# Keys and values of a differential attention's projection as seven products of halves over 768 tokens

## The chip, the cores and the metric

One Trainium2 chip; the kernel runs on one of its cores. The metric is the device time of the whole kernel in microseconds. All tensors are float32.

## What is computed

The reference is two transformer blocks over a sequence of 512 tokens of width 1024. The second block has, beside an RWKV mixer, a differential attention with four heads of twice 64 columns. Its projection takes the normed and modulated tokens and a normed context of 256 tokens:

```
DIFF_QK = DIFF_HEADS * 2 * DIFF_HEAD      # 4 * 2 * 64 = 512
DIFF_V  = DIFF_HEADS * 2 * DIFF_HEAD      # 512
# w_in_2: 1024 x 3232; columns 1696 to 2208 are q, to 2720 are k, to 3232 are v
# q = a @ Wq                (512 tokens), scaled by 64 ** -0.5
# k = [ctx; a] @ Wk         (256 + 512 = 768 tokens)
# v = [ctx; a] @ Wv         (768 tokens)
# q, and k of the 512 tokens, then get the axial rotary step:
#   x * cos + rot(x) * sin, per head of 64 columns
# lam = exp(lam_q1 . lam_k1) - exp(lam_q2 . lam_k2) + LAM_INIT
```

## The kernel before, in words

The program is a list of phases. Each engine runs its own list of instructions, and semaphores order them; at the end of a phase every engine waits for the others. Weights come in tiles of 1024 x 256 (1 MB) through a ring of four slots. The sync engine (SP) issues the loads in order; the load into a used slot waits until both halves of the tile that lay there are done (`half_done`).

The phase that changes is `diff_projection` (line 2129). Six tiles hold q (two), k (two) and v (two). `load_columns` in its `sync` issues them; the sixth waits for the second tile, that is for the last q block. Only behind it, in the same queue, stand the DMAs that count up `k.rope_in` to 16 * 6: the table with rotation matrix, cosine and sine (`const_rope`, 576 KB), a 640 KB piece of weights for a later phase, and the four small lambda vectors.

TensorE works through twelve halves in order (`halves`). A q half is one block of 128 features over the 512 tokens, 8 matmuls of 512 columns (`block_feature`, line 509), accumulated in one bank; the first of them is `Lead.block` (line 534), which starts while the norm is still writing. A k half is 8 matmuls of 256 columns (context, `C`) and 8 of 512 (tokens, `A`). A v half takes the tokens as stationary operand: three tiles of 128 tokens, each 8 matmuls of 256 columns (`block_token`, line 542). The banks go round in three pairs. Behind the first k half TensorE waits for `rope_in`; then one or two rotations are done behind each half: a matmul with the rotation matrix into bank 6 or 7, in turn (line 2190). Rotation n waits until the rope n-2 is finished (`roped`).

VectorE copies or scales each finished half out of PSUM (lines 2197 to 2203) and, behind a rotation, makes three linked operations of 128x512: bank times sine (line 2214), block times cosine (2215), their sum (2216). Each waits for the one before. ScalarE has only one small exponential.

Two phases of the first block already compute projections as seven products (`class Seven`, line 1280, `class Unit`, line 1396): the weight tile of 1024 x 256 and the input are both cut into quarters, and seven products of quarters, in the order `SEVEN_ORDER = (1, 2, 6, 5, 7, 4, 3)`, each into its own bank, replace eight. VectorE makes four differences of the input quarters once (`input_sums`, line 1360), four of the weights for each tile (`weight_sums`, lines 1370 to 1373, and `last_sum`, line 1379, which overwrites a quarter and therefore waits for product 2), and seven additions out of the banks (`add`, line 1393: c11, u2, v2, u3, c22, c21, c12). ScalarE copies product 1 (line 1354). A unit is either by feature (weights stationary, line 1344) or by token (tokens stationary, line 1341). There, an input is one tensor of 512 tokens, and each quarter is 256 tokens wide.

Of the kernel before, what the change touches and what calls it, by code (L numbers as in the profile page):

```python
# [20 lines left out]
P = 128  # L21
D = 1024
KD = D // P
S = 512
# [777 lines left out]
def input_projection_a(k, aside, lead):  # L802
# [6 lines left out]
    T = view(M, A_K, 4, 4, N2)  # L809
    w = k.a["w_in_a"][0].rearrange("(c p) n -> p c n", p=P)  # L810
# [10 lines left out]
    units = [Unit(2, A, T, first, feature(U, 4))]  # L821
    units += [Unit(3 + c, A, T, first, token(c), True) for c in range(3)] + [Unit(6, A, T, first, feature(QM, 0))]
# [457 lines left out]
class Seven:  # L1280
# [4 lines left out]
    def __init__(self, k, t0, units, scratch, copies):  # L1285
        self.t0, self.units, self.base = t0, units, k.sevens
        k.sevens += len(units)
        self.product, self.sum, self.copied, self.added, self.inputs = (k.seven[x] for x in SEVEN_SIGNALS)
        self.S, self.CP = view(k.M, scratch, 2, 2, 512), view(k.M, copies, 3, N2)
        self.half_done, self.k = k.half_done, k  # L1290
# [27 lines left out]
    def bank(self, p):  # L1318
        return self.k.bank[SEVEN_ORDER.index(p)][:, 0:N2]

    def multiply(self, pe, u, p):
# [13 lines left out]
        B11, B12, B21, B22 = unit.x  # L1335
        T1, T2, T3, T4 = unit.turned
# [19 lines left out]
    def input_sums(self, dve, u):  # L1356
        unit = self.units[u]
        B11, B12, B21, B22 = unit.x
        T1, T2, T3, T4 = unit.turned
        self.k.dve.link(dve.tensor_tensor(T1, B12, B11, ALU.subtract))  # L1360
        self.k.dve.link(dve.tensor_tensor(T2, B22, T1, ALU.subtract))
        dve.tensor_tensor(T3, B22, B12, ALU.subtract)
        dve.tensor_tensor(T4, B21, T2, ALU.subtract).then_inc(self.inputs, 1)
# [17 lines left out]
    def add(self, dve, u, c):  # L1381
# [3 lines left out]
        flat = (lambda x: x.rearrange("p (t f) -> p t f", t=2)) if unit.by_token else (lambda x: x)  # L1385
# [10 lines left out]
class Unit:  # L1396


    def __init__(self, tile, x, turned, inputs, out, by_token=False):
        self.tile, self.inputs, self.out, self.by_token = tile, inputs, out, by_token  # L1400
        self.x = (x[:, 0:4, 0:N2], x[:, 0:4, N2:S], x[:, 4:8, 0:N2], x[:, 4:8, N2:S])
        self.turned = [turned[:, n, :, :] for n in range(4)]


def input_projection_b(k, lead):
# [7 lines left out]
    TB, TA = view(M, A_MIX, 4, 4, N2), view(M, A_SCR + 2 * S, 4, 4, N2)  # L1413
# [13 lines left out]
    units = [Unit(2, B, TB, first + 1, feature(K, 4))]  # L1427
    units += [Unit(3 + c, B, TB, first + 1, token(c), True) for c in range(3)]
    units += [Unit(7 + c, A, TA, first + 2, feature(Q, 2 * c)) for c in range(3)] + [Unit(10, A, TA, first + 2, feature(QM, 0))]
# [699 lines left out]
def diff_projection(k, lead):  # L2129
# [9 lines left out]
    halves = [("q", b) for b in range(4)] + [("k", b) for b in range(4)] + [("v", c, t) for c in range(2) for t in range(2)]  # L2139
# [5 lines left out]
    turned, dots, exps, roped = k.sem("rotated"), k.sem("lam_dots"), k.sem("lam_exps"), k.sem("roped")  # L2145
    blocks = [Q[:, n, :] for n in range(4)] + [K[:, n, NC_CTX:] for n in range(4)]
    k.lam = lam[:, 3:4]
    pair = lambda h: h if h < 4 else (h - 4) % 3
    turned_at = {4: (0,), 5: (1,), 6: (2,), 7: (3,), 8: (4, 5), 9: (6,), 10: (7,)}
    tok = lambda t: (lambda q: C[:, q, t * P:(t + 1) * P]) if t < 2 else (lambda q: A[:, q, (t - 2) * P:(t - 1) * P])  # L2150
# [10 lines left out]
    def last_user(h):  # L2161
        return max(g for g in range(h) if pair(g) == pair(h))

    def tensor(k, pe):
        for h, half in enumerate(halves):
            if h % 2 == 0:
                wt = k.pe_stream.take(KD, 256)
            if h >= 4:
                pe.wait_ge(read, last_user(h) + 1)
            two = [k.bank[2 * pair(h)], k.bank[2 * pair(h) + 1]]  # L2170
            if h == 0:
                lead.block(k, pe, two[0], wt, lambda q: A[:, q, :])
                continue
            if half[0] == "v":
                for n in range(3):
                    dst = two[n // 2][:, (n % 2) * 256:(n % 2 + 1) * 256]
                    mm = block_token(pe, dst, tok(3 * half[2] + n), wt, KD)
            else:
                c0 = (half[1] % 2) * P
                if half[0] == "k":  # L2180
                    block_feature(pe, two[1][:, :NC_CTX], wt, c0, P, lambda q: C[:, q, :], KD)
                mm = block_feature(pe, two[0], wt, c0, P, lambda q: A[:, q, :], KD)
            mm.then_inc(k.half_done, 1)
            if h == 4:
                pe.wait_ge(k.rope_in, 16 * 6)
            for n in turned_at.get(h, ()):
                pe.wait_ge(read, 4 if n < 4 else n + 1)
                if n >= 2:
                    pe.wait_ge(roped, n - 1)
                pe.matmul(k.bank[6 + n % 2], rot, blocks[n], start=True, stop=True).then_inc(turned, 1)  # L2190

    def vector(k, dve):
        for h, half in enumerate(halves):
            dve.wait_ge(k.half_done, 2 * t0 + h + 1)
            o = 1024 * pair(h)
            if half[0] == "q":
                ins = dve.tensor_scalar(Q[:, half[1], :], k.psum[:, o:o + S], HEAD ** -0.5, None, ALU.mult)
            elif half[0] == "k":
                dve.tensor_copy(K[:, half[1], NC_CTX:], k.psum[:, o:o + S])
                ins = dve.tensor_copy(K[:, half[1], :NC_CTX], k.psum[:, o + S:o + S + NC_CTX])  # L2200
            else:
                _, c, t = half
                ins = dve.tensor_copy(V[:, 3 * t:3 * t + 3, c * 256:(c + 1) * 256],
                                      k.psum[:, o:o + 768].rearrange("p (a b) -> p a b", a=3))
            ins.then_inc(read, 1)
            if h == 3:
                dve.wait_ge(k.rope_in, 16 * 6)
                for n in range(2):
                    k.dve.link(dve.tensor_tensor(prod[:, n, :], L[:, 2 * n, :], L[:, 2 * n + 1, :], ALU.mult))
                dve.tensor_reduce(lam[:, 0:2], prod, AX_X, ALU.add).then_inc(dots, 1)  # L2210
            for n in turned_at.get(h, ()):

                dve.wait_ge(turned, n + 1)
                k.dve.link(dve.tensor_tensor(T[:, n, :], k.bank[6 + n % 2], sin, ALU.mult))
                k.dve.link(dve.tensor_tensor(blocks[n], blocks[n], cos, ALU.mult))
                dve.tensor_tensor(blocks[n], blocks[n], T[:, n, :], ALU.add).then_inc(roped, 1)
# [1255 lines left out]
```

## Time and profile before

| what | value |
|---|---|
| kernel, median of 3 runs | 2633.59 us (2629.1 to 2636.01) |
| profiled execution: span | 2625.4 us |
| TensorE busy | 2481.6 us, 95% of the span |
| VectorE busy | 1344.9 us, 51% |
| ScalarE busy | 513.1 us, 20% |
| the phase's stage, first q block to last v half | about 1425 to 1545 us of the span |

The profile is of one execution, and its span runs from the first to the last instruction; the profile gives no total of its own beside the span. The three times of the table's first row are whole executions and hold what lies around the span as well. The chain that ended last follows the work back from the last instruction; a line's share in it is what that line holds of the time. A row of the timeline has start, duration, engine, line, operation, shapes and count; in brackets stands the idle time of the engine before it and what released it. The granted clock of TensorE (PEclk) has two levels here, 1.00 (2.4 GHz) and 0.50 (1.2 GHz), and stretches give their mean.

### The profile page before, as it was taken

The numbers are of one execution on the slowest core, as the hardware profiler recorded it, in microseconds if no ns is written. First come the engines' busy times: TensorE is split into PE (matmuls) and PEld (weight loads), VectorE is DVE, ScalarE is ACT, GpSimd is POOL, SyncE is SP. The second block draws the span as 40 slices with busy tenths as digits, with TensorE's granted clock in tenths as the row PEclk, the third lists the DMA queues.
The fourth block names the chain that finished last, engine by engine and source line by source line (L and its number), as shares of the span: only waits on it lengthen the run. The fifth ranks groups of instructions, "written<-read, shape, count | busy, mean of one in ns | idle before, by whom it ended". The sixth has DMA issues, their size and how long they took to land.

```text
span 2625.4 us, 45306 instructions
## 1 busy us (share of the span) xinstructions
PE 2481.6 (95%) x19512; PEld 1930.4 (74%) x19512; DVE 1344.9 (51%) x2582; ACT 513.1 (20%) x1033; POOL 127.6 (5%) x106
## 2 busy tenths in 40 slices
PE   8989999999999999999998999999889898999997
PEld 5945888888586547888886564557888846888786
DVE  5635555533444426555434245465666437777533
ACT  2122100100102421010001024223434212212100
POOL 0000000000000000000000000002322200000000
PEclk9988999999999999999999989999999998999998
DMA  5323222233222013232234210300000033222232
GB/s 168 121 80 128 96 66 97 77 89 108 64 66 65 1 61 103 94 97 84 69 89 134 80 32 1 102 16 3 4 4 4 4 113 113 89 73 97 57 84 68
DMA packets 221166, 190.28 MB, mean 72 GB/s; under 512 B 8727, under 2 KB 219064, under 8 KB 220968
## 3 DMA queue, kind: packets, MB, share of 16 engines
q1 hardware_dynamic: 220674, 187.29, 23.0%
q8 instruction: 155, 2.54, 0.4%
q14 instruction: 43, 0.35, 0.0%
q10 hardware_dynamic: 294, 0.09, 0.0%
HBM read 185.25 MB, written 2.10 MB: 71 GB/s over the span
## 4 chain that ended last, share of the span: by engine, by line
PE 87%; DVE 6%; ACT 2%; issue 1%; SPq 1%; POOL 1%; DMA 1%; DVEq 0%; POOLq 0%; ACTq 0%
PE psum L1630 31%; PE psum L1840 15%; PE psum L512 8%; PE psum L2700 6%; PE psum L1130 4%; PE psum L1344 3%; PE psum L1341 3%; PE psum L3255 2%; PE psum L542 2%; PE psum L1066 1%; PE psum L2251 1%; PE psum L2707 1%; PE psum L2269 1%; PE psum L1109 1%; PE psum L325 1%
## 5 line engine op out<-in xcount | busy, mean ns | idle before, releaser
L1630 PE MATMUL psum<-sbuf 128*128 128x256 f32 x3696 | 804.6, 381 | 3.5 <-DVE sbuf L476 1.9
L1630 PEld LDWEIGHTS psum<-sbuf 128*128 128x128 f32 x3696 | 707.6, 192 | 100.3 <-issue 4.3
L1840 PE MATMUL psum<-sbuf 128*128 128x256 f32 x1848 | 405.2, 383 | 11.1 <-DVE sbuf L1858 5.5
L1840 PEld LDWEIGHTS psum<-sbuf 128*128 128x128 f32 x1848 | 354.4, 192 | 61.6 <-DVE sbuf L1858 6.3
L1714 DVE TENSOR_TENSOR sbuf<-sbuf,psum 128x256 f32<-128x256 f32 x462 | 177.8, 417 | 200.3 <-PE psum L1630 199.0
L512 PE MATMUL psum<-sbuf 128*128 128x512 f32 (+3 forms) x688 | 250.0, 522 | 4.3 <-DVEq L617 4.0
L2700 PE MATMUL psum<-sbuf 64*64 64x64 f32 (+1 forms) x5952 | 209.0, 224 | 31.7 <-DVE sbuf L3092 10.2
L2700 PEld LDWEIGHTS psum<-sbuf 64*64 64x64 f32 x5952 | 194.8, 137 | 43.5 <-issue 23.0
L512 PEld LDWEIGHTS psum<-sbuf 128*128 128x128 f32 (+2 forms) x688 | 130.4, 191 | 115.6 <-issue 103.0
L1876 DVE TENSOR_TENSOR sbuf<-sbuf,psum 128x256 f32<-128x256 f32 x84 | 34.2, 419 | 231.9 <-PE psum L1840 231.5
L427 POOL TENSOR_TENSOR sbuf<-sbuf 128x512 f32<-128x512 f32 x30 | 37.8, 1278 | 1922.5 <-DVE sbuf L413 1922.3
L1130 PE MATMUL psum<-sbuf 128*128 128x512 f32 x256 | 117.0, 607 | 0.0
L1650 ACT ACTIVATE sbuf<-sbuf 128x512 f32<-128x512 f32 x44 | 27.7, 630 | 399.7 <-DVE sbuf L1714 399.7
L3157 POOL TENSOR_TENSOR sbuf<-sbuf 128x512 f32<-128x512 f32 x60 | 74.9, 1272 | 558.6 <-DVE sbuf L3081 528.2
L1130 PEld LDWEIGHTS psum<-sbuf 128*128 128x128 f32 x256 | 48.1, 195 | 53.0 <-issue 53.0
L1700 DVE TENSOR_TENSOR sbuf<-sbuf 128x512 f32<-128x512 f32 x66 | 44.5, 690 | 81.1 <-PE psum L1630 67.1
L1344 PE MATMUL psum<-sbuf 128*128 128x256 f32 x392 | 85.4, 380 | 0.0
L1344 PEld LDWEIGHTS psum<-sbuf 128*128 128x128 f32 x392 | 74.4, 190 | 11.1 <-issue 1.3
L1178 DVE TENSOR_REDUCE sbuf<-psum 128x1 f32<-128x256 f32 (+3 forms) x80 | 36.8, 460 | 87.6 <-PE psum L1066 51.8
L3092 DVE TENSOR_TENSOR sbuf<-sbuf,psum 128x256 f32<-128x256 f32 x120 | 47.5, 403 | 62.4 <-PE psum L2700 62.0
L1341 PEld LDWEIGHTS psum<-sbuf 128*128 128x128 f32 x672 | 75.4, 192 | 0.1
L1341 PE MATMUL psum<-sbuf 128*128 128x128 f32 x672 | 75.4, 275 | 0.0
(283 smaller groups left out, 2670.7 us busy)
## 6 DMA issues: line engine op xcount, KB each, us to landing
sbuf<-in_w_mod_dram SPq DMA_DIRECT2D x24, 1024.0 KB, 5.2
sbuf<-in_w_ffn_gate_dram SPq DMA_DIRECT2D x22, 1024.0 KB, 5.5
sbuf<-in_w_ffn_up_dram SPq DMA_DIRECT2D x22, 1024.0 KB, 7.6
sbuf<-in_w_ffn_down_dram SPq DMA_DIRECT2D x32, 704.0 KB, 5.9
sbuf<-in_w_up_dram SPq DMA_DIRECT2D x22, 1024.0 KB, 7.3
sbuf<-in_w_out_dram SPq DMA_DIRECT2D x12, 1024.0 KB, 7.5
sbuf<-in_w_in_dram SPq DMA_DIRECT2D x12, 1024.0 KB, 5.4
sbuf<-in_w_down_dram SPq DMA_DIRECT2D x16, 704.0 KB, 5.8
```

The lines of the kernel that those rows point to most:

```text
L512: mm = pe.matmul(bank, w[:, q, c0:c0 + m], rhs(k0 + q), start=start and q == 0, stop=stop and q == kc - 1)
L542: mm = pe.matmul(bank, act_chunk(q), w[:, q, :], start=q == 0, stop=q == kc - 1)
L1130: mm = pe.matmul(bank_of(b), tiles[b // 2][:, q, (b % 2) * P:(b % 2) * P + P], MIX[:, q, :], start=q == 0, stop=q == KD - 1)
L1341: mm = pe.matmul(self.bank(p)[:, t * P:(t + 1) * P], x[:, q, t * P:(t + 1) * P], w[:, q, :], start=q == 0, stop=q == 3)
L1344: mm = pe.matmul(self.bank(p), w[:, q, :], x[:, q, :], start=q == 0, stop=q == 3)
L1630: mm = pe.matmul(bank, w[:, q, :], rhs[:, q, :], start=q == 0, stop=q == 3)
L1714: dve.tensor_tensor(out, base, bank_of(u, p, t), ALU.add).then_inc(s["added"], 1)
L1840: mm = pe.matmul(bank_of(g, p), wt[:, q, :], rhs_of[p][:, q, :], start=q == 0, stop=q == UNITS - 1)
L2700: mm = pe.matmul(out[h], lhsT[h], rhs[h], start=start, stop=stop)
L3092: dve.tensor_tensor(y, y, k.bank[d][:, 256:512], ALU.subtract).then_inc(sems["xy"], 1)
L3157: pool.tensor_tensor(split(LOFF[lv]), split(GB[g % 2][:, :, 0, :]), both_level(lv), ALU.mult).then_inc(sems["loff"], 1)
L3255: mm = pe.matmul(block_bank(b), tiles[b // 2][:, q, (b % 2) * P:(b % 2 + 1) * P], MIX[:, q, :], start=q == order(b)[0], stop=q == order(b) ...
```

## The change

Only k and v of `diff_projection` are computed in another way. The q blocks stay as they were, though each now has its own bank (0, 2, 4, 6). Then four units of seven products follow: two by feature for k, two by token for v, each over all 768 tokens of context and tokens together. A quarter of the input is 512 features by 384 tokens; the first half of the tokens is made of 256 of `C` and 128 of `A`, the second lies in `A` alone. So the classes take a list of tensors: a product with an own half as moving operand has as many pieces as tensors it spans. The four differences of the inputs lie in space that is free in this phase. All rotations use bank 7, and rotation n waits for rope n-1. The wait for `rope_in` stands between the q blocks and the units. The list of the sync engine is not changed. In the two phases of the first block only the form of the arguments changes.

```diff
 class Seven:
-    def __init__(self, k, t0, units, scratch, copies):
+    def __init__(self, k, t0, units, scratch, copies, width=S // 2):
...
-        x = {1: B11, 2: B21, 6: T2, 5: T1, 7: T3, 4: T4, 3: B22}[p]
         if unit.by_token:
-            for t in range(2):
+            for t, x in enumerate(unit.token_tiles(p)):
                 for q in range(4):
-                    mm = pe.matmul(self.bank(p)[:, t * P:(t + 1) * P], x[:, q, t * P:(t + 1) * P], w[:, q, :], start=q == 0, stop=q == 3)
+                    mm = pe.matmul(self.bank(p)[:, t * P:(t + 1) * P], x[:, q, :], w[:, q, :], start=q == 0, stop=q == 3)
         else:
-            for q in range(4):
-                mm = pe.matmul(self.bank(p), w[:, q, :], x[:, q, :], start=q == 0, stop=q == 3)
+            for c0, c1, x in unit.moving(p):
+                for q in range(4):
+                    mm = pe.matmul(self.bank(p)[:, c0:c1], w[:, q, :], x[:, q, :], start=q == 0, stop=q == 3)
...
 def diff_projection(k, lead):
+    units = [Unit(2 + c, [C, A], turned, first, feature(2 * c)) for c in range(2)]
+    units += [Unit(4 + c, [C, A], turned, first, token(c), True) for c in range(2)]
+    seven = Seven(k, t0, units, A_MIX + KD * 160, D_PT + 8 * S, HALF_ALL)
+    q_bank = lambda h: k.bank[2 * h]
+    turned_at = {0: (0, 1, 2, 3), 1: (), 2: (4, 5), 3: (6, 7)}
...
+    def rotate(k, pe, n):
+        pe.wait_ge(read, 4)
+        if n >= 4:
+            seven.wait_added(pe, n // 2 - 2, "c12")
+        if n >= 1:
+            pe.wait_ge(roped, n)
+        pe.matmul(k.bank[7], rot, blocks[n], start=True, stop=True).then_inc(rotated, 1)
...
     def tensor(k, pe):
+        for h in range(4):
...
+        pe.wait_ge(k.rope_in, 16 * 6)
+        for u in range(len(units)):
+            for n, p in enumerate(SEVEN_ORDER):
+                if u == 0 and n % 2 == 0:
+                    pe.wait_ge(read, n // 2 + 1)
+                seven.multiply(pe, u, p)
+                if n < len(turned_at[u]):
+                    rotate(k, pe, turned_at[u][n])
+            k.pe_stream.n += 1
...
     def vector(k, dve):
+        def rope(n):
+            dve.wait_ge(rotated, n + 1)
+            k.dve.link(dve.tensor_tensor(T[:, n, :], k.bank[7], sin, ALU.mult))
+            k.dve.link(dve.tensor_tensor(blocks[n], blocks[n], cos, ALU.mult))
+            dve.tensor_tensor(blocks[n], blocks[n], T[:, n, :], ALU.add).then_inc(roped, 1)
+
+        seven.input_sums(dve, 0)
+        seven.weight_sums(dve, 0)
+        for h in range(4):
             dve.wait_ge(k.half_done, 2 * t0 + h + 1)
...
+            dve.tensor_scalar(Q[:, h, :], q_bank(h), HEAD ** -0.5, None, ALU.mult).then_inc(read, 1)
+        dve.wait_ge(k.rope_in, 16 * 6)
...
+        for u in range(len(units)):
+            ropes = list(turned_at[u])
+            seven.last_sum(dve, u)
+            for c in ("c11", "u2", "v2"):
+                seven.add(dve, u, c)
+                if ropes:
+                    rope(ropes.pop(0))
+            if u + 1 < len(units):
+                seven.weight_sums(dve, u + 1)
+            for c in ("u3", "c22", "c21", "c12"):
+                if ropes:
+                    rope(ropes.pop(0))
+                seven.add(dve, u, c)
...
     def scalar(k, act):
         act.wait_ge(dots, 1)
         act.activation(lam[:, 0:2], lam[:, 0:2], ACT.Exp).then_inc(exps, 1)
+        for u in range(len(units)):
+            seven.copy(act, u)
```

## Rows read from the trace of the kernel before

**Rows 1.** The page: span, busy time, chain by engine, one group of loads.

```profile
span 2625.4 us, 45306 instructions
...
PE 2481.6 (95%) x19512; PEld 1930.4 (74%) x19512; DVE 1344.9 (51%) x2582; ACT 513.1 (20%) x1033; POOL 127.6 (5%) x106
...
PE 87%; DVE 6%; ACT 2%; issue 1%; SPq 1%; POOL 1%; DMA 1%; DVEq 0%; POOLq 0%; ACTq 0%
...
L1341 PEld LDWEIGHTS psum<-sbuf 128*128 128x128 f32 x672 | 75.4, 192 | 0.1
```

**Rows 2.** Timeline of TensorE over the stage: start us, duration us, what, count.

```profile
1434.31 31.08 PE L512 MATMUL psum<-sbuf 128*128 128x512 f32 x80
1465.82 1.13 PE L2190 MATMUL psum<-sbuf 128*128 128x512 f32 x2 [0.43 <-DMA sbuf<-in_lam_k_dram]
...
1477.11 1.02 PE L2190 MATMUL psum<-sbuf 128*128 128x512 f32 x2
1477.96 10.48 PE L512 MATMUL psum<-sbuf 128*128 128x256 f32 x32
1488.28 1.02 PE L2190 MATMUL psum<-sbuf 128*128 128x512 f32 x2
...
1500.32 10.52 PE L542 MATMUL psum<-sbuf 128*128 128x256 f32 x48
1510.68 1.88 PE L2190 MATMUL psum<-sbuf 128*128 128x512 f32 x4
...
1546.69 0.71 PE L2251 MATMUL psum<-sbuf 64*128 64x512 f32 x2 [1.33 <-DVEq L617]
```

**Rows 3.** Timeline of VectorE over the same stage.

```profile
1455.11 0.69 DVE L2197 TENSOR_SCALAR sbuf<-psum 128x512 f32<-128x512 f32 x1 [6.17 <-PE psum L512]
...
1478.25 0.68 DVE L2214 TENSOR_TENSOR sbuf<-psum,sbuf 128x512 f32<-128x512 f32 x1
1478.96 0.69 DVE L2215 TENSOR_TENSOR sbuf<-sbuf 128x512 f32<-128x512 f32 x1
1479.69 0.69 DVE L2216 TENSOR_TENSOR sbuf<-sbuf 128x512 f32<-128x512 f32 x1
...
1545.39 0.96 DVE L2203 COPY sbuf<-psum 128x768 f32<-128x768 f32 x1 [8.21 <-PE psum L542]
```

**Rows 4.** The chain that ended last, in order of time, 1455 to 1480.

```profile
1455.66 0.44 SPq L2156
...
1459.53 6.25 DMA sbuf<-in_lam_k_dram
1465.78 0.04 issue
```

**Rows 5.** Timeline of TensorE, seven products of the first block and one wait.

```profile
709.98 12.25 PE L1344 MATMUL psum<-sbuf 128*128 128x256 f32 x56
...
732.78 26.96 PE L1341 MATMUL psum<-sbuf 128*128 128x128 f32 x240
759.68 7.04 PE L512 MATMUL psum<-sbuf 128*12 128x512 f32 x16
...
1286.26 6.96 PE L1840 MATMUL psum<-sbuf 128*128 128x256 f32 x24 [4.31 <-DVE sbuf L1858]
```

**Rows 6.** The source line of the first input difference: ns min/median/max.

```profile
L1360 DVE TENSOR_TENSOR sbuf<-sbuf x3: 1218/1226/1228, 24.4 to 735.2; 128x1024 f32<-128x1024 f32 x3
```

**Rows 7.** Timeline of VectorE, last_sum and the first add of a unit.

```profile
713.63 0.69 DVE L1379 TENSOR_TENSOR sbuf<-sbuf 128x512 f32<-128x512 f32 x1 [19.11 <-PE psum L1344]
714.25 0.41 DVE L1393 TENSOR_TENSOR sbuf<-sbuf,psum 128x256 f32<-128x256 f32 x1
```

**Rows 8.** Stretches: length, busy by engine, granted clock, DMA share, GB/s.

```profile
1286.00:1289.40 3.40, 3.14 (x8) 2.53 (x9) 3.40 (x4) 0.00 (x0) 0.00 (x0) 0.51 0.00 0
...
1546.00:1552.20 6.20, 3.08 (x14) 1.50 (x15) 2.71 (x7) 1.96 (x4) 0.00 (x0) 1.00 0.52 169
1552.20:1565.80 13.60, 13.19 (x33) 6.60 (x30) 9.15 (x19) 5.58 (x11) 0.00 (x0) 0.50 0.00 0
```

More of the change, by code:

```diff
@@ L809, in input_projection_a @@
     T = view(M, A_K, 4, 4, N2)
+    turned = [T[:, n] for n in range(4)]
     w = k.a["w_in_a"][0].rearrange("(c p) n -> p c n", p=P)
@@ L819, in token @@
         return lambda b, n: V[:, 2 * n:2 * n + 2, c * 256 + b * P:c * 256 + b * P + P]
-    units = [Unit(2, A, T, first, feature(U, 4))]
-    units += [Unit(3 + c, A, T, first, token(c), True) for c in range(3)] + [Unit(6, A, T, first, feature(QM, 0))]
+    units = [Unit(2, [A], turned, first, feature(U, 4))]
+    units += [Unit(3 + c, [A], turned, first, token(c), True) for c in range(3)] + [Unit(6, [A], turned, first, feature(QM, 0))]
     seven = Seven(k, t0, units, A_SCR, A_SCR + 2048)
@@ L1357, in input_sums, with difference @@
         unit = self.units[u]
-        B11, B12, B21, B22 = unit.x
         T1, T2, T3, T4 = unit.turned
[L1360 to L1363, printed above, removed]
+        def difference(out, plus, minus):
+            edges = sorted({c for x in (plus, minus) for a, b, _ in x for c in (a, b)})
+            part = lambda x, a, b: next(v[:, :, a - c0:b - c0] for c0, c1, v in x if c0 <= a and b <= c1)
+            for a, b in zip(edges, edges[1:]):
+                ins = dve.tensor_tensor(out[:, :, a:b], part(plus, a, b), part(minus, a, b), ALU.subtract)
+            return ins
+        whole = lambda x: [(0, self.width, x)]
+        B11, B12, B21, B22 = unit.parts
+        self.k.dve.link(difference(T1, B12, B11))
+        self.k.dve.link(difference(T2, B22, whole(T1)))
+        difference(T3, B22, B12)
+        difference(T4, B21, whole(T2)).then_inc(self.inputs, 1)
     def weight_sums(self, dve, u):
@@ L1384, in add @@
         unit = self.units[u]
-        flat = (lambda x: x.rearrange("p (t f) -> p t f", t=2)) if unit.by_token else (lambda x: x)
+        flat = (lambda x: x.rearrange("p (t f) -> p t f", f=P)) if unit.by_token else (lambda x: x)
         out = flat(self.CP[:, n, :]) if b is None else unit.out(b, n)
@@ L1412, in input_projection_b @@
     Q, K, V, QM, NEGC = view(M, A_Q, 6, S), view(M, A_K, 6, S), view(M, A_V, 4, MAIN), view(M, A_QM, 2, S), view(M, A_NEGC, S)
-    TB, TA = view(M, A_MIX, 4, 4, N2), view(M, A_SCR + 2 * S, 4, 4, N2)
+    TB, TA = ([view(M, o, 4, 4, N2)[:, n] for n in range(4)] for o in (A_MIX, A_SCR + 2 * S))
     wkv = k.a["w_shared_kv"].rearrange("(c p) n -> p c n", p=P)
@@ L1425, in token @@
         return lambda b, n: V[:, 2 * n:2 * n + 2, c * 256 + b * P:c * 256 + b * P + P]
-    units = [Unit(2, B, TB, first + 1, feature(K, 4))]
-    units += [Unit(3 + c, B, TB, first + 1, token(c), True) for c in range(3)]
-    units += [Unit(7 + c, A, TA, first + 2, feature(Q, 2 * c)) for c in range(3)] + [Unit(10, A, TA, first + 2, feature(QM, 0))]
+    units = [Unit(2, [B], TB, first + 1, feature(K, 4))]
+    units += [Unit(3 + c, [B], TB, first + 1, token(c), True) for c in range(3)]
+    units += [Unit(7 + c, [A], TA, first + 2, feature(Q, 2 * c)) for c in range(3)] + [Unit(10, [A], TA, first + 2, feature(QM, 0))]
     seven = Seven(k, t0, units, A_MN, A_SP)
@@ L2183, in tensor @@
[L2183 to L2190, printed above, removed]
-    def vector(k, dve):
-        for h, half in enumerate(halves):
-            dve.wait_ge(k.half_done, 2 * t0 + h + 1)
[L2195 to L2216, printed above, removed]
```

65 lines of the change are left out of this document (38 added, 27 removed).

## The prediction

> **What bounds the kernel now.** I read the page first: TensorE is busy for 95% of the span and 87% of the chain that ended last is its matmuls [rows 1]. So time is gained where TensorE gets less to do and lost where it has to wait. Next I read the timeline of TensorE over the stage that changes [rows 2]. From 1434.31 on one row follows the other; the only wait in the stage is one of 0.43 us, at 1465.82, for a DMA. At 1546.69 the attention begins. The timeline of VectorE [rows 3] shows what the rotary step costs there, and that it always ends long before TensorE wants anything from it: the kernel before rotates through two alternating banks, and a rotation waits only for the rope of the last but one.
>
> **What the sync queue does** is the second thing to read. The table of the rotation (const_rope), a weight piece and four small vectors are issued only at 1455.66 and after, because that queue first waits to refill a ring slot that is freed by the last q block. The last of the six lands after 6.25 us, at 1465.8 [rows 4]. Before, TensorE meets this wait behind the first k block, so the first k block (10.3 us, below) covers all of it but 0.43 us.
>
> **The matmuls, removed and added.** Each float32 matmul stands in the trace as two rows. A v half has 48 rows of 256 columns and lasts from 1500.32 to 1510.68, 10.36 us: 0.2158 from start to start. A k block lasts from 1477.96 to 1488.28, 10.32 us, and the rotation before it from 1477.11 to 1477.96, 0.86 with the rounding [rows 2]. As the block has 16 rows of 256 and 16 of 512 columns, a 512-column row takes (10.32 - 16 x 0.2158)/16 = 0.429. Removed: four k blocks of 10.32 and four v halves of 10.36, 82.7 us. Added: two feature units and two token units. In a feature unit, five products have 8 rows of 384 columns. The trace before has none with all 128 rows of the array; I take the middle of its neighbours, 0.322, with ends 0.216 and 0.429, so 2.58 a product. The first two products are split where ctx ends, 8 rows of 256 and 8 of 128 columns, 8 x (0.2158 + 0.112) = 2.62. A unit is 5 x 2.58 + 2 x 2.62 = 18.1. A token unit is 7 x 3 x 4 x 2 = 168 rows of 128 columns; those of the first block take (759.68 - 732.78)/240 = 0.1121 each [rows 5], so 18.8. The four units: 73.9 us. **Saved: 8.8 us.** (By columns alone 1/8 of 82.7, 10.3, would go; 128-column rows give part back.)
>
> Here a rule speaks against the change. The row shows 0.1121 us for a 128-column row, little over half of a 256-column one [rows 5]. The Trainium skill, page "TensorE: Matmul & The Clock Gate", section "Back-to-back issue gap", puts the sustained pace of weight load and matmul pairs at N=128 at about 81 ns for one pass, which would be 162 ns for a row of two passes, an estimate from that page, and 336 x 0.050 = 17 us more for the two token units. The trace disagrees, and the sum goes by the trace.
>
> **VectorE's new work** is four differences of the inputs, of 1536 columns each. They stand at 1.22 us for 1024 columns [rows 6], so about 1.8 each (bounds 1.2 and 2.4), 7.2 in all, and three weight sums of 0.69. They start when the norm is done at about 1430 and end at about 1439.5, beside the q blocks, which go to four different banks until 1455 [rows 2]. This delays only the scaling of q0, which nobody wants before 1455: cost nothing; if that cover were gone, up to 9.5 us. The q copies, ScalarE's copy of product 1 (0.4 us a unit, on an idle engine), and the differences of weights for units 1 to 3 lie beside products of 2.6 us each: nothing. At the end 0.96 us of the last copy [rows 3] becomes one add of 0.55: -0.4.
>
> **The DMA wait, moved.** The new code waits for all six landings right behind the q blocks, at 1455.0 (VectorE scales the last q block at 1455.11 [rows 3]), before the first product. The sync queue's list is the same and waits for the same q block, so the landing stays at 1465.8. Behind the wait in TensorE's queue stands everything; nothing else can fill it. The k block that covered it is gone: 10.8 us idle against 0.4, **+10.4**. (Bounds: 8 if the small vectors land sooner, 12 if later.)
>
> **The rotations, serial now.** All use bank 7, and rotation n waits until VectorE has finished rope n-1; on VectorE that rope stands behind an add, and this add behind the product just before. TensorE's order is product 1, rotation 0, product 2, rotation 1, product 6, rotation 2, product 5, rotation 3. So for each rotation but the first of a unit TensorE waits out the whole chain. The hand-over to VectorE is read from the first block: its products began at 709.98, two of them are 16 rows x 0.2158 = 3.45 us, to 713.43, and last_sum started at 713.63: 0.20 [rows 5, 7]. From last_sum to the next add are 0.62 [rows 7]; an add of 256 columns is 0.41 and the rope's PSUM step of 512 is 0.68, so one of 384 is 0.55, and 0.50 from its start to the next, as starts overlap ends by 0.05 to 0.08; the rope from 1478.25 to 1479.69 + 0.69, 2.13 [rows 3]; back to TensorE 0.05 (an estimate from the 0.04 between the landing and 1465.82 [rows 4]). Behind product 2: 0.20 + 0.62 + 0.50 + 2.13 + 0.05 = 3.5. Behind products 6 and 5, without last_sum: 2.9. Unit 0 has rotations 1, 2, 3 (3.5 + 2.9 + 2.9), units 2 and 3 one each behind product 2 (3.5 each): **+16.3**. Queued behind each is the next product, so nothing hides it.
>
> **The clock.** Before, the stage runs at 2.4 GHz. Waits of TensorE have been followed by half clock (1.2 GHz): after one of 4.31 us [rows 5] the clock stood at 0.51 for 3.4 us with 3.14 of matmuls, 1.6 us lost; at the attention's start 3.08 us busy of 6.2 was enough, and 13.6 us at 0.50 followed [rows 8]. After the 10.8 us wait I take 2.2 us lost (1.6 to 3.4). In the rotations of unit 0 TensorE waits for 9.3 us of about 20, an idle share like the attention's start: 2.9 lost (0 to 8). One wait of 3.5 in each of units 2 and 3: 1.45 each (0 to 3.4). **+8.0**. The Trainium skill, same page, section "A second HAM failure mode: psum-queue depth-cycling", says the same of short idle spells between groups of matmuls that go through the banks in turn: they make the clock swing. If it holds in full, rival C below results.
>
> **The sum** on the profiled execution: -8.8 - 0.4 + 10.4 + 16.3 + 8.0 = +25.5 us, on its span of 2625.4, so a span of 2650.9. The profile gives no time of its own for that execution beside the span; the median of three runs is 2633.59, 8.2 above it (the runs: 3.7 to 10.6), which I take for what lies around the span; so **2659.1 us**. All is on TensorE's path, and no later stage has slack to take it back; the stage after it starts when this one ends.
>
> **Rivals.**
> A. The table has landed when TensorE asks. Then 10.4 and the 2.2 of clock behind it go: +12.9, 2646.5. For it: nothing in the sync list is new, and a queue could be quicker; against: the issue at 1455.66 itself is later than 1455.0 [rows 4]. Chance 0.05.
> B. The waits for ropes don't drop the clock; only the DMA wait does. +25.5 - 5.8 = +19.7, 2653.3. For: each is shorter than the 4.31 us that did. Chance 0.20.
> C. The clock swings all through. Unit 0 up to rotation 3 holds 4 x 2.6 + 4 x 0.86 = 13.8 us of matmul time that doubles (instead of 5.1 lost), units 2 and 3 lose 3.4 each (instead of 1.45): +12.6, 2671.7. For: the 13.6 us at 0.50 [rows 8]. Chance 0.15.
> D. The other side: both kinds of wait are covered. VectorE would have to finish rope n-1 inside the product that runs meanwhile: add and rope are 2.63 and a product 2.6, so the order decides. If the rope went ahead of the add, or the rotation were one product later, the waits would be nought from that point on, and with a landing before 1455 only -8.8 - 0.4 would be left: 2624.4, faster. Against: the diff puts the add first, and both conditions must hold. Chance 0.02.
> E. The change doesn't save what it says: if in the token units loads of 128 columns no longer ran beside matmuls, a row would take the 0.192 us of a load (in the page's group of those products [rows 1]) instead of 0.112, 336 x 0.08 = 27 us more: 2686. The skill's pace above, taken literally, would give 17 of these 27. Against: the same form ran at 0.1121 for 240 rows [rows 5]. Chance 0.03.
>
> **How the numbers follow.** Forecast 0.55, A 0.05, B 0.20, C 0.15, D 0.02, E 0.03. The range runs from A to a little past C: the lower end 2645 takes A and a short count of the waits, the upper 2675 takes C with the re-rolled clock at the attention's start, where 13.6 us at half are now in the time and may be more or less after. About 0.15 is left out. The measurement of this kernel tells about 0.3%, 7.9 us, from no change. A to C and E are above it: slower 0.95; part of D and of a low A lies within: same 0.03; faster 0.02.
>
> **What would show each step.** In the timeline after: an idle of 10 to 11 us before the first product of the stage, released by the DMA; idle of about 3.5, 2.9, 2.9 before the rotations 1 to 3 and 3.5 before 5 and 7, released by the last rope line; PEclk below 1 behind them; the units' rows at 0.32 and 0.112 us. The prediction is wrong if the landing comes before the q blocks end, if VectorE's chain is shorter than 2.9, or if a full unit takes over 19 us.

## The result, and the profile after

The changed kernel takes 2652.74 us (median of four runs, 2648.81 to 2658.76) against 2632.48 for the kernel before in the same comparison: ratio 1.0087, 95% interval 1.007 to 1.0103. (This ratio is not the quotient of the two medians, which is 1.0077; the same holds for the ratios further down. Differences in us go by the medians.) It is slower by 20 us; the forecast was 2659.1 in a range of 2645 to 2675. The profiled execution is the slowest of the four, 2658.76 us.

The page of the changed kernel: span, busy time, the chain by engine.

```profile
span 2657.0 us, 45723 instructions
...
PE 2486.4 (94%) x19672; PEld 1935.6 (73%) x19672; DVE 1370.0 (52%) x2620; ACT 515.5 (19%) x1037; POOL 127.5 (5%) x106
...
PE 87%; DVE 7%; issue 2%; ACT 1%; SPq 1%; POOL 1%; DMA 1%; DVEq 0%; POOLq 0%; ACTq 0%
```

The page hardly differs from [rows 1]: VectorE and issue have one point more of the chain each, ScalarE one less. TensorE is busy for 4.8 us more than before, although 1/8 of the multiplications of k and v is gone; a matmul at half clock is busy for twice as long (a rotation takes 1.02 us at full and 2.04 at half clock, rows below). What happened is only to be seen in the stage. The timeline of TensorE over it, in place of [rows 2]:

```profile
1438.21 20.76 PE L512 MATMUL psum<-sbuf 128*128 128x512 f32 x48
1469.82 4.98 PE L1344 MATMUL psum<-sbuf 128*128 128x256 f32 x16 [10.84 <-DMA sbuf<-in_lam_k_dram]
1474.63 1.02 PE L2214 MATMUL psum<-sbuf 128*128 128x512 f32 x2
1475.49 2.78 PE L1344 MATMUL psum<-sbuf 128*128 128x256 f32 x16
1481.67 2.05 PE L2214 MATMUL psum<-sbuf 128*128 128x512 f32 x2 [3.39 <-DVE sbuf L2239]
1483.51 4.86 PE L1344 MATMUL psum<-sbuf 128*128 128x384 f32 x8
1491.23 2.04 PE L2214 MATMUL psum<-sbuf 128*128 128x512 f32 x2 [2.86 <-DVE sbuf L2239]
1493.07 3.50 PE L1344 MATMUL psum<-sbuf 128*128 128x384 f32 x8
1499.43 1.10 PE L2214 MATMUL psum<-sbuf 128*128 128x512 f32 x2 [2.86 <-DVE sbuf L2239]
1500.37 26.04 PE L1344 MATMUL psum<-sbuf 128*128 128x384 f32 x96
...
1536.02 2.04 PE L2214 MATMUL psum<-sbuf 128*128 128x512 f32 x2 [3.39 <-DVE sbuf L2239]
...
1561.56 1.10 PE L2214 MATMUL psum<-sbuf 128*128 128x512 f32 x2 [3.39 <-DVE sbuf L2239]
...
1578.69 1.14 PE L2299 MATMUL psum<-sbuf 64*128 64x512 f32 x4 [1.00 <-DVEq L617]
```

Six brackets are the answer. The wait of 0.43 us of [rows 2] has become one of 10.84, released by the same DMA; and five rotations (L2214) have a wait of their own, released by the last line of a rope (L2239). From the second q block to the attention this stage takes 1578.69 - 1438.21 = 140.5 us; before it was 1546.69 - 1434.31 = 112.4 [rows 2]. That is 28.1 us, more than the whole difference of the medians; more on this below.

The chain that ended last, at the place of [rows 4], and behind it the chain through product 2 and rotation 1:

```profile
1459.55 0.44 SPq L2203
...
1463.58 6.20 DMA sbuf<-in_lam_k_dram
...
1475.66 2.63 PE psum L1344 x16
1478.31 0.04 DVE sbuf L1388
...
1478.92 0.55 DVE sbuf L1402
1479.47 0.61 DVE sbuf L2237
1480.10 0.70 DVE sbuf L2238
1480.83 0.70 DVE sbuf L2239
...
1481.67 2.05 PE psum L2214 x2
```

The sync queue issues the table at the same distance from the last q block as before, and TensorE now has nothing to do until it has landed. Behind product 2 stands last_sum (L1388), the add (L1402) and the three operations of the rope, one after the other, and only then rotation 1. In the chain before, no VectorE line stood here.

Stretches of the changed kernel, columns as in [rows 8]:

```profile
1469.80:1474.10 4.30, 4.29 (x12) 3.57 (x13) 0.73 (x3) 1.49 (x2) 0.00 (x0) 0.50 0.00 0
...
1480.90:1487.80 6.90, 6.13 (x9) 3.20 (x10) 0.62 (x1) 0.00 (x0) 0.00 (x0) 0.51 0.00 0
...
1491.20:1494.60 3.40, 3.37 (x5) 1.75 (x6) 0.00 (x0) 0.00 (x0) 0.00 (x0) 0.50 0.00 0
1494.60:1535.50 40.90, 35.16 (x154) 24.01 (x153) 17.73 (x30) 0.98 (x2) 0.00 (x0) 1.00 0.16 52
1535.50:1539.00 3.50, 2.98 (x8) 1.98 (x9) 0.37 (x1) 0.00 (x0) 0.00 (x0) 0.51 0.00 0
...
1562.90:1566.30 3.40, 3.40 (x18) 3.40 (x18) 0.00 (x0) 0.00 (x0) 0.00 (x0) 0.50 0.00 0
```

Five of the six waits come with a stretch at half clock, which begins during the wait or up to 1.3 us behind it. The wait of 2.86 us before rotation 3, at 1499.43, has none: from 1494.60 to 1535.50 the clock stood at 1.00. The busy time in the five stretches at half is 4.29 + 6.13 + 3.37 + 2.98 + 3.40 = 20.2 us, of which half is lost: 10.1 us. In the kernel before the clock stood at 2.4 GHz over the whole stage:

```profile
1433.00:1546.00 113.00, 111.93 (x388) 73.38 (x386) 26.83 (x43) 1.49 (x2) 0.00 (x0) 1.00 0.19 59
```

### The profile page after: what moved, and what is told of

The parts are those of the page before. It is cut to its first block, busy times and chain, and to the rows that moved or that the text cites. A ratio compares the mean times of both kernels' runs of the same rounds, so it can differ in the third digit from the quotient of the medians.

```text
span 2657.0 us, 45723 instructions
## 1 busy us (share of the span) xinstructions
PE 2486.4 (94%) x19672; PEld 1935.6 (73%) x19672; DVE 1370.0 (52%) x2620; ACT 515.5 (19%) x1037; POOL 127.5 (5%) x106
## 4 chain that ended last, share of the span: by engine, by line
PE 87%; DVE 7%; issue 2%; ACT 1%; SPq 1%; POOL 1%; DMA 1%; DVEq 0%; POOLq 0%; ACTq 0%
PE psum L1665 30%; PE psum L1875 14%; PE psum L512 7%; PE psum L2748 6%; PE psum L1344 5%; PE psum L1340 4%; PE psum L1131 4%; PE psum L3303 2%; PE psum L1067 1%; PE psum L2299 1%; PE psum L2755 1%; PE psum L2317 1%; PE psum L1110 1%; POOL sbuf L427 1%; PE psum L325 1%
## 5 line engine op out<-in xcount | busy, mean ns | idle before, releaser
L1665 PE MATMUL psum<-sbuf 128*128 128x256 f32 x3696 | 804.4, 381 | 3.5 <-DVE sbuf L476 1.9
L1665 PEld LDWEIGHTS psum<-sbuf 128*128 128x128 f32 x3696 | 706.1, 191 | 101.5 <-issue 3.1
L1875 PE MATMUL psum<-sbuf 128*128 128x256 f32 x1848 | 404.9, 382 | 11.1 <-DVE sbuf L1893 5.5
L1875 PEld LDWEIGHTS psum<-sbuf 128*128 128x128 f32 x1848 | 353.6, 192 | 62.1 <-DVE sbuf L1893 6.3
L1749 DVE TENSOR_TENSOR sbuf<-sbuf,psum 128x256 f32<-128x256 f32 x462 | 177.8, 417 | 200.1 <-PE psum L1665 198.9
L2748 PEld LDWEIGHTS psum<-sbuf 64*64 64x64 f32 x5952 | 194.2, 136 | 45.6 <-issue 25.5
L512 PE MATMUL psum<-sbuf 128*128 128x512 f32 (+3 forms) x560 | 207.2, 527 | 4.3 <-DVEq L617 4.0
L512 PEld LDWEIGHTS psum<-sbuf 128*128 128x128 f32 (+2 forms) x560 | 105.0, 190 | 98.4 <-issue 87.6
L1911 DVE TENSOR_TENSOR sbuf<-sbuf,psum 128x256 f32<-128x256 f32 x84 | 34.2, 419 | 231.9 <-PE psum L1875 231.5
L1344 PE MATMUL psum<-sbuf 128*128 128x256 f32 (+2 forms) x536 | 127.5, 400 | 10.8 <-DMA sbuf<-in_lam_k_dram 10.8
L1344 PEld LDWEIGHTS psum<-sbuf 128*128 128x128 f32 x536 | 102.6, 197 | 38.5 <-DMA sbuf<-in_lam_k_dram 11.7
L1340 PEld LDWEIGHTS psum<-sbuf 128*128 128x128 f32 x1008 | 116.0, 195 | 2.8 <-issue 2.5
L1340 PE MATMUL psum<-sbuf 128*128 128x128 f32 x1008 | 115.9, 278 | 0.0
L1402 DVE TENSOR_TENSOR sbuf<-sbuf,psum 128x256 f32<-128x256 f32 (+1 forms) x119 | 53.5, 451 | 93.9 <-PE psum L1344 52.4
L1131 PEld LDWEIGHTS psum<-sbuf 128*128 128x128 f32 x256 | 47.9, 194 | 53.3 <-issue 53.3
```

The costliest lines, as they stand in the source:

```text
L512: mm = pe.matmul(bank, w[:, q, c0:c0 + m], rhs(k0 + q), start=start and q == 0, stop=stop and q == kc - 1)
L1131: mm = pe.matmul(bank_of(b), tiles[b // 2][:, q, (b % 2) * P:(b % 2) * P + P], MIX[:, q, :], start=q == 0, stop=q == KD - 1)
L1340: mm = pe.matmul(self.bank(p)[:, t * P:(t + 1) * P], x[:, q, :], w[:, q, :], start=q == 0, stop=q == 3)
L1344: mm = pe.matmul(self.bank(p)[:, c0:c1], w[:, q, :], x[:, q, :], start=q == 0, stop=q == 3)
L1402: dve.tensor_tensor(out, base, flat(self.bank(p)), ALU.add).then_inc(self.added, 1)
L1665: mm = pe.matmul(bank, w[:, q, :], rhs[:, q, :], start=q == 0, stop=q == 3)
```

## The experiments

The measured time outside the stage moves by some us from run to run, and the kernel before has medians of 2630.2 to 2632.8 in the four comparisons; a difference of medians from different comparisons is good to about 2 us, an estimate from that spread. The kernel before has one median for each comparison, and kernels that share it were measured together. The changed kernel was measured in another comparison than its variants; where a fall against it is given below, the same fall counted against the kernel before of each row is 1.6 us smaller (10.5 us for early_table, 20.9 for rope_first, 7.7 for keep_warm). Two numbers are given for each kernel: the median beside the kernel before on the same chip, and the stage in its profile, from the second q block's first row to the attention's first row.

| kernel | median us | before, same chip | ratio (95%) | stage us |
|---|---|---|---|---|
| before | 2632.48 | | | 112.4 |
| changed | 2652.74 | 2632.48 | 1.0087 (1.007 to 1.0103) | 140.5 |
| early_table | 2640.67 | 2630.9 | 1.0031 (1.0019 to 1.0043) | 126.9 |
| rope_first | 2630.23 | 2630.9 | 0.9995 (0.9987 to 1.0004) | 115.9 |
| both | 2617.31 | 2630.9 | 0.994 (0.9928 to 0.9952) | 102.6 |
| keep_warm | 2643.49 | 2630.9 | 1.0046 (1.003 to 1.0063) | 130.5 |
| plain_wait_early | 2643.86 | 2632.83 | 1.0047 (1.0029 to 1.0064) | 125.2 |
| before_again | 2632.88 | 2632.83 | 1.0004 (0.9993 to 1.0014) | 112.9 |
| both_warm | 2612.83 | 2632.83 | 0.9929 (0.9913 to 0.9945) | 103.6 |
| both_2 | 2616.72 | 2630.21 | 0.9952 (0.9939 to 0.9966) | 102.6 |
| both_warm_2 | 2614.48 | 2630.21 | 0.9941 (0.9929 to 0.9954) | 103.6 |

**early_table: the table ahead of the last two weight tiles.**

```diff
-        load_columns(k, w, 1696, 3232)
+        load_columns(k, w, 1696, 2720)
         for s in k.phase_end.values():
             sp.wait_ge(s, k.phase_index["layer_norm1"] + 1)
...
+        load_columns(k, w, 2720, 3232)
```

> The changed kernel with one edit in the sync queue's list: the rotation table and its five companions are issued ahead of the last two weight tiles (those of v), not behind them. Theory (the moved DMA wait is 10.8 us of idle TensorE plus about 2.2 us of half clock behind it): the idle before the first product falls from 10.84 to under 0.5 us, the time by 12 to 13 us, from 2652.7 to about 2640. Rival (the transfers only change places and the v tiles come late, or TensorE then waits at the first rotation instead): the time stays within 3 us of 2652.7 and a wait on the table or on a v tile shows up later. Rival (the loss is in the units themselves, not in waits): the idle goes but the time hardly moves.

The sync queue and TensorE's first product of this kernel, from two timelines:

```profile
1429.86 0.34 SPq L2203 DMA_DIRECT2D sbuf<-in_const_rope_dram  x1
...
1441.12 14.11 SPq L113 DMA_DIRECT2D sbuf<-in_w_in_dram  x2
```

```profile
1454.66 2.78 PE L1344 MATMUL psum<-sbuf 128*128 128x256 f32 x16
1457.27 1.02 PE L2215 MATMUL psum<-sbuf 128*128 128x512 f32 x2
```

The table is issued at 1429.86, 25 us ahead of the last q block's end, and product 1 follows the q block with no idle time; the late v tiles make nobody wait. The median falls by 12.1 us, the stage by 13.6. The five rope waits stay as they were (3.39 and 2.86 us). So about 12 us of the loss came from the order in which the transfers were issued.

**rope_first: the first rope of a unit ahead of last_sum and c11.**

```diff
             ropes = list(turned_at[u])
+            if ropes:
+                rope(ropes.pop(0))
             seven.last_sum(dve, u)
```

> The changed kernel with one edit in VectorE's order: in a unit with rotations the first rope goes ahead of last_sum and c11, so that it runs beside product 2. Theory (TensorE waits because each rope stands behind an add that stands behind the product just before): a rope of 2.1 us fits beside a product of 2.6, the five waits of 3.39, 2.86, 2.86, 3.39 and 3.39 us (15.9 in all) fall to under 1 us each and under 2 in all, the half clock behind them (about 7.8 us of loss in the profile) goes too; time falls by 16 to 23 us, to 2630 to 2637. Rival (bank 7 being single is what serializes, whatever the order): the waits stay above 2 us each and the time falls by less than 6 us. Rival (the clock recovers nothing): exactly the 14 to 16 us of waits go, 2637 to 2639.

TensorE in this kernel, unit 0, and the clock from there to the end of the units:

```profile
1472.44 2.78 PE L1344 MATMUL psum<-sbuf 128*128 128x256 f32 x16
1475.06 1.02 PE L2214 MATMUL psum<-sbuf 128*128 128x512 f32 x2
1475.92 2.74 PE L1344 MATMUL psum<-sbuf 128*128 128x384 f32 x8
1478.62 1.10 PE L2214 MATMUL psum<-sbuf 128*128 128x512 f32 x2
```

```profile
1471.10:1549.00 77.90, 77.90 (x479) 62.51 (x478) 39.29 (x64) 1.96 (x4) 0.00 (x0) 1.00 0.13 41
```

The edit moves the first rope ahead of last_sum and c11, and with it each later rope of the unit one addition ahead, so that every rope runs beside a product. This one change in VectorE's list takes away all five waits: between rows the idle time is gone, except for 0.12 us before rotation 2 (1475.92 + 8 x 0.3224 = 1478.50, the rotation at 1478.62). Bank 7 is still the only one. The median falls by 22.5 us, the stage by 24.6, that is the 15.9 of waits, 0.8 that the brackets don't count (five times 0.16 us, explained under "The rope waits" below) and the clock behind them, (6.13 + 3.37 + 2.98 + 3.40)/2 = 7.9. The rival "single bank" falls, and so does "the clock recovers nothing".

**both: the two edits together.**

> Both edits together, the table early and the first rope of a unit ahead of last_sum. Theory (the seven products themselves save 8.8 us of matmul rows and 0.4 at the end, everything else was wait and clock): faster than the kernel before by 8 to 10 us, 2622 to 2625, and the granted clock is 1.00 over the whole stage from the second q block to the last product. Rival (the units cost more than their rows, by VectorE's extra work or by 128-column rows): the time comes out at 2632 or above.

The stage of this kernel as one stretch (it begins 3.6 us ahead of the second q block), and VectorE in its first unit:

```profile
1434.00:1540.20 106.20, 105.19 (x554) 75.88 (x552) 51.71 (x83) 3.33 (x6) 0.00 (x0) 1.00 0.20 63
```

```profile
1461.85 0.69 DVE L2238 TENSOR_TENSOR sbuf<-psum,sbuf 128x512 f32<-128x512 f32 x1 [2.08 <-PE psum L2215]
...
1464.47 0.69 DVE L1388 TENSOR_TENSOR sbuf<-sbuf 128x512 f32<-128x512 f32 x1 [0.48 <-PE psum L1344]
...
1465.54 0.68 DVE L2238 TENSOR_TENSOR sbuf<-psum,sbuf 128x512 f32<-128x512 f32 x1
```

Full clock and no wait for data but that of 1.00 us at the phase's end. The rope (L2238) runs at 1461.85, beside product 2, and last_sum (L1388) follows it; rope 1 starts at 1465.54, beside product 6. The stage is 9.8 us shorter than before; 8.8 saved in rows and 0.4 at the end were forecast, and the wait of 0.43 us before went as well. This version beats both kernels: 0.994, and 0.9952 when measured again. The medians say 13.6 and 13.5 us, 4 more than the stage, so the time lies below the 2622 to 2625 that were expected; what the other 4 us are stays open (see the last part of the next section).

**keep_warm: the waits stay, but are filled with matmuls whose results are never read.**

```diff
     def rotate(k, pe, n):
...
+            if n not in (4, 6):
+                if n >= 4:
+                    seven.wait_added(pe, {5: 1, 7: 2}[n], "c12")
+                for _ in range(11):
+                    pe.matmul(k.bank[6][:, HALF_ALL:512], k.ident, k.ident, start=True, stop=True)
             pe.wait_ge(roped, n)
...
+        pe.wait_ge(read, 1)
+        for _ in range(12):
+            pe.matmul(k.bank[7], k.ident, A[:, 0, :], start=True, stop=True)
         pe.wait_ge(k.rope_in, 16 * 6)
```

> The changed kernel with idle matmuls put where TensorE waits: 12 of 512 columns (10.3 us) into bank 7 in the DMA wait, 11 of 128 columns (2.5 us) into spare columns of bank 6 in each of the five rope waits; their results are never read. The waits end at the same time as before. Theory (the waits also cost 8 to 10 us by half clock behind them): granted clock 1.00 over the stage, time 8 to 10 us lower, 2643 to 2645. Rival (the clock drops by itself, or costs only the 2.2 us behind the DMA wait): 2650 to 2653. Rival (the added matmuls only delay what waits): slower than 2652.7.

Two rotations of this kernel, and the stage as one stretch:

```profile
1471.41 2.62 PE L2217 MATMUL psum<-sbuf 128*128 128x128 f32 x22
1474.87 1.12 PE L2219 MATMUL psum<-sbuf 128*128 128x512 f32 x2 [0.84 <-DVE sbuf L2247]
...
1478.41 2.62 PE L2217 MATMUL psum<-sbuf 128*128 128x128 f32 x22
1481.34 1.12 PE L2219 MATMUL psum<-sbuf 128*128 128x512 f32 x2 [0.32 <-DVE sbuf L2247]
```

```profile
1433.40:1562.90 129.50, 125.60 (x679) 91.64 (x677) 47.06 (x77) 3.45 (x6) 0.00 (x0) 1.00 0.16 52
```

From product 2 to rotation 1 it takes 6.08 us here (the product starts at 1468.79) and 6.18 in the changed kernel: the fill of 22 rows and the 0.84 us behind it end where VectorE ends. Nothing useful was added, yet the median falls by 9.3 us and the stage by 10.0, because the clock now stays at 2.4 GHz. (One of its six runs took 2654.72 us, the others 2639.7 to 2644.62.) Kernels measured together give nearly the same price. early_table is 23.4 us above both, of which 16.7 are the rope waits; rope_first is 12.9 above it, of which 10.9 are the DMA wait; 6.7 and 2.0 us are left for the clock. So the clock costs the changed kernel 8 to 10 us; the 10.1 worked out from its stretches is at the upper end. The rival of a clock that costs only the 2.2 us behind the DMA wait falls; so does rival B of the prediction, by which only the DMA wait lowers it.

**plain_wait_early: the kernel before, with the wait for the table moved ahead of the first k block.**

```diff
         for h, half in enumerate(halves):
...
+            if h == 4:
+                pe.wait_ge(k.rope_in, 16 * 6)
             if h >= 4:
                 pe.wait_ge(read, last_user(h) + 1)
...
-            if h == 4:
-                pe.wait_ge(k.rope_in, 16 * 6)
```

> The kernel before with one edit: the wait for the six landings stands ahead of the first k block, not behind it; no seven products, no new rotations. Theory (the moved wait alone costs the 10.3 us of its cover and about 2 us of half clock, whatever products follow): 12 to 13 us slower than the kernel before, ratio about 1.0047, idle of 10.8 us in place of 0.43. Rival (it only costs beside the new work, or later slack takes it back): under 5 us slower.

```profile
1466.70 12.46 PE L512 MATMUL psum<-sbuf 128*128 128x256 f32 x32 [11.34 <-issue]
```

```profile
1466.70:1470.50 3.80, 3.80 (x9) 3.09 (x10) 0.67 (x3) 1.49 (x2) 0.00 (x0) 0.50 0.00 0
```

In the first row, from the timeline, the wait stands at 11.34 us (here put down to "issue", as two waits stand in a row), and the block lasts 12.46 in place of 10.48 because the first 3.8 us run at half clock (second fence, a stretch). The median rises by 11.0 us, one less than expected, and the stage by 12.8. The moved wait costs this without any seven products.

**before_again: the kernel before, unchanged.**

> The kernel before, unchanged, profiled once more. In the profiles taken so far everything outside the changed stage sums to 2504 us in the kernel before and to 2503 to 2507 in the others, while by medians the others gain 4 to 5 us more than their stage does. Theory (the first profile of before is one of its faster executions, and the rest of the time lies in granted clock outside the stage): ratio 1.000 within its interval, and this profile's time outside the stage differs from 2504 us by several us with a different count of half-clock stretches. Rival (the shift of later work by the change gives a lasting gain): the profile repeats 2504.

The ratio is 1.0004. Its stage is 112.9 us, its span 2632.5 against 2625.4. The RWKV loop, far behind the stage, from phase end to phase end as a stretch, first in the kernel before, then here:

```profile
1796.40:2100.40 304.00, 267.40 (x8804) 252.89 (x8804) 186.67 (x405) 118.01 (x253) 89.59 (x72) 0.98 0.02 4
```

```profile
1795.60:2107.80 312.20, 269.37 (x8804) 254.21 (x8804) 186.91 (x405) 118.14 (x253) 89.60 (x72) 0.98 0.02 4
```

The same instructions take 304.0 us in one execution and 312.2 in the other; TensorE is busy for 2 of these 8 us, the rest is idle time. So the first profile of the kernel before is one of its quicker executions, and the difference of 31.6 us between the two spans (2657.0 - 2625.4) overstates the change. The theory had put the difference into the granted clock, and there it was wrong: the mean clock is 0.973 in both profiles, and the 8 us are idle time. (The 2504 us of the expectation leave out the first q block too; without it, as in the table, it is 2513.0.) Outside the stage and this loop the two profiles of the kernel before agree within 2 us.

**both_warm: both edits, and unread matmuls at the start of the attention.**

```diff
+        pe.wait_ge(roped, 8)
+        for _ in range(2):
+            pe.matmul(k.bank[7], k.ident, A[:, 0, :], start=True, stop=True)
...
     def scores(pe, u, m):
+        if u in (1, 2) and m == 0:
+            for cols in ((512, 512, 256) if u == 1 else (256,)):
+                pe.matmul(k.bank[7][:, :cols], k.ident, k.H[:, 0, :cols], start=True, stop=True)
```

> The version with both edits and, at the start of the attention, a few matmuls whose results are never read, in bank 7: two of 512 columns ahead of the phase boundary, 2.1 us ahead of the second pair of scores, 0.4 us ahead of the third. In the profile of the version without them TensorE is at half clock from 1545.2 to 1558.8 there, 13.6 us, after waits of 1.00 and 2.43 us. Theory (short waits at the start of the attention cost clock like those of the rotations): the clock stays 1.00 to at least 20 us into the attention and the time falls by 4 to 7 us, from 2617.3 to 2611 to 2613. Rival (that stage is not bound by TensorE, but by the chain of VectorE and ScalarE): the clock stays up and the time falls by less than 2 us.

The first 37.2 us of the attention, in the version without these matmuls and in the one with them:

```profile
1540.20:1577.40 37.20, 32.81 (x110) 16.59 (x111) 26.07 (x55) 19.25 (x36) 0.00 (x0) 0.82 0.09 29
```

```profile
1537.80:1575.00 37.20, 34.50 (x134) 17.95 (x134) 29.48 (x62) 22.10 (x42) 0.00 (x0) 1.00 0.07 24
```

The clock stays at 2.4 GHz, and in the same time VectorE and ScalarE get 3.4 and 2.9 us more done. The median is 4.5 us below that of the version with both edits, but from another comparison (20.0 us below its own kernel before, against 13.6). The two versions were then measured side by side:

> The version with both edits once more, beside the next kernel on one chip. By its first measurement 0.994 of the kernel before, so about 2617; by its stage alone (111.4 us against 121.2) it gains 9.8 us, which would be 0.9963. Theory (the stage is all that lasts): 0.996. Rival (4 to 5 us more are gained, as in the first measurement): 0.994.

> The version with both edits and the unread matmuls at the start of the attention, beside the version without them on one chip. Its first profile had the start of the attention, to the next phase's first half-clock stretch, 4.3 us shorter and the stage itself 1.0 us longer. Theory (that is what the clock is worth there): 3 to 4 us faster than the version without them, with intervals that no longer overlap much. Rival (noise of the clock elsewhere): no difference over 1.5 us.

2616.72 without and 2614.48 with the matmuls, 0.9952 (0.9939 to 0.9966) and 0.9941 (0.9929 to 0.9954): 2.2 us, less than the 3 to 4 expected, and the intervals overlap. The direction is that of the theory in both comparisons, but neither it nor the size is clear of the noise. (The 111.4 and 121.2 us of the expectation count the first q block in.) For both_2, 0.9952 lies between the 0.9963 of its stage and the 0.994 of its first measurement, and decides for neither.

## Why the prediction came out as it did

The measured time lies in the range, and the waits and their releasers are those that were forecast. The sizes of single steps, and what lies outside the stage, came out as follows.

**The matmul rows.** Forecast 0.322 us for a row of 384 columns and 0.1121 for one of 128. In the version with both edits, the 96 rows from 1472.20 to 1498.08 hold three whole products and a feature unit: 25.88 us, and 3 x 2.58 + 18.14 is the same. 144 rows of 128 columns take 1505.15 to 1521.23, 0.1117 each. The four units are 2 x 18.14 + 2 x 18.76 = 73.8 us (forecast 73.9), the saving 8.9 (8.8). The Trainium skill, page "TensorE: Matmul & The Clock Gate", section "Back-to-back issue gap", puts the sustained pace of weight load and matmul pairs of 128 columns at about 81 ns a pair. The trace disagrees: 0.1117 us for a row of two passes is 56 ns for each, with a weight load to each row. Rival E falls by the same rows.

**The DMA wait.** Forecast 10.8 us idle, measured 10.84, and its price by two experiments: 12.1 us by medians (13.6 by the stage) when it is taken away, and 11.0 (12.8 by the stage) when it is added to the kernel before, both with the clock behind it, against 10.4 + 2.2 = 12.6.

**The rope waits.** Forecast 3.5, 2.9, 2.9, 3.5 and 3.5, sum 16.3; the brackets show 3.39, 2.86, 2.86, 3.39 and 3.39, 15.9. A bracket counts from the end of a matmul's row. That end lies 0.16 us behind the point at which the next row starts where nothing waits (product 2 starts at 1475.49, lasts 2.78, and the next row would start after 2.62), so the cost from start to start is 0.16 more each (rotation 1: 1481.67 - 1475.49 - 2.62 = 3.56), in all 16.7. Rival D named the point from which these waits vanish, the rope ahead of the add, and rope_first is that point; its chance of 0.02 was low because the diff has the add first, and so the kernel as changed has the waits.

**VectorE's new work.** The four differences were forecast at 1.8 us each beside the q blocks; the two that the program does in one piece take 1.758 (L1364 below). The other two are split where ctx ends, which the forecast left out, and take 1.22 and 0.68 each; all six pieces last 7.15 us, from 1433.99 on, against 7.2 forecast. No row of TensorE waits for them. An add of 384 columns was forecast at 0.55 and takes 0.553.

```profile
L1402 DVE TENSOR_TENSOR sbuf<-sbuf,psum 128x384 f32<-128x384 f32 x28 | 15.5, 553 | 44.2 <-PE psum L1344 23.0 <-PE psum L1340 20.8
...
L1364 DVE TENSOR_TENSOR sbuf<-sbuf 128x1536 f32<-128x1536 f32 x2 | 3.5, 1758 | 0.1
```

**The clock.** Forecast 8.0; worked out from the stretches of this execution 10.1, and 9.3 by the medians of keep_warm. The term that was too small is that of unit 0: 2.9 forecast, (6.13 + 3.37)/2 = 4.8 lost. Rival C, with 8.7 more in unit 0, was too high: between the stretches at half the clock came back, at 1487.8 and at 1494.6. By the number alone rival B, 2653.3, fits the median of 2652.74 better than the forecast of 2659.1. It is refuted by the traces and by keep_warm, not by the time; its number is met because the medians show 8 us less than the stage, see below. The section "A second HAM failure mode: psum-queue depth-cycling" of the same page of the Trainium skill says that short idle spells between groups of matmuls make the clock swing. This trace agrees for four of the five rope waits and not for the one before rotation 3.

**The sum and the median.** The sum of the stage was +25.5 and this profile has +28.1, of which 2.1 are the clock's and 0.4 the waits for ropes. Two steps about what lies outside the stage failed. First, "8.2 above it", taken "for what lies around the span": the changed kernel's profiled execution took 2658.76 us with a span of 2657.0, so 1.8 us lie around the span, and the other 6.4 are that the profiled execution of before was a quick one. It did no harm only because it puts the sum on the median, which was luck. Second, the stage's cost was taken over in full ("no later stage has slack to take it back"): the stage's +28.1 appears as +20.3 in the medians. The forecast lies 6.4 us too high: 5.2 in the step itself (25.5 against 20.3), and 1.1 because the median of the kernel before came out at 2632.48 and not 2633.59.

Where the 8 us between stage and medians come from isn't shown. Part may be this one execution, the slowest of the four and 6.0 us above their median. Four other versions with seven products also come out 4 to 6 us better by medians than by stage (early_table +9.8 against +14.5, rope_first -0.7 against +3.5, both -13.6 against -9.8, keep_warm +12.6 against +18.1); plain_wait_early, without them, 1.8. The profiles don't show the same: outside the stage (span less stage) they have 2508.4, 2513.0 and 2519.6 us without seven products, and 2511.5 to 2516.5 in the six with them whose attention is unchanged. Nor does the RWKV loop, where the two executions of the kernel before differ by 8 us. From its first matmul to the first one behind it, it takes 304.4, 308.1 and 312.5 us in the three profiles without seven products, and 305.5 to 309.4 in the eight with them. Whether the change gains something outside its stage, or the kernel before merely had few quick executions, stays open.

## What to carry to other kernels

A wait is paid where it stands in the queue, not where its semaphore is raised: before moving one, look at when it is satisfied and at which work covered it, and move the issue rather than the wait (here about 12 us, by putting six DMAs ahead of two tiles that nobody needed yet). Where a matmul waits for VectorE each time round, order VectorE's list so that what TensorE asks for next comes first; here that was worth 21 to 25 us, more than twice the 9 us that the seven products save in matmuls. And price every wait of TensorE with the clock behind it: here it was about half of the waits' own length in the rotations (7.9 us for 15.9).

## What was not expected of the hardware

- Filling TensorE's waits with matmuls that compute nothing made the kernel 8 to 10 us faster, with the chains that TensorE waits for unchanged (granted clock 1.00 over 129.5 us, against five stretches at half).
- At the start of the attention the clock stays at half for 13.6 to 20.5 us although TensorE is busy for nearly all of them; in the changed kernel:

```profile
1583.30:1603.80 20.50, 19.82 (x51) 10.49 (x49) 12.82 (x27) 8.83 (x19) 0.00 (x0) 0.50 0.00 0
```

  In the stage of the projection, whose matmuls use all 128 rows, it came back after 3.4 to 6.9 us (4.3 us of work behind the DMA wait). The attention's score matmuls use 64 rows; that this is the cause wasn't tried.
- The same program's RWKV loop took 304.0 us in one execution and 312.2 in another, at the same mean clock of 0.98.
